# Modulation of a SwiGLU block folded on VectorE in 32-column blocks, and the recurrent mixer's prelude in the block of its main part

**Trace summary.** The page is one execution under the profiler, slowest core; times in us unless marked ns, Lnnn a source line. Parts: engine busy times, 40 slices in busy tenths (PEclk is TensorE's granted clock), DMA queues, the critical chain, the costliest instruction groups (busy, mean ns, idle before and its releaser), DMA issues. The chain is left out here.

```text
span 3663.0 us, 56717 instructions
## 1 busy us (share of the span) xinstructions
PE 3479.4 (95%) x22614; PEld 2828.1 (77%) x22614; DVE 1935.9 (53%) x2730; ACT 1188.3 (32%) x1733; POOL 378.8 (10%) x272
## 2 busy tenths in 40 slices
PE   5999998999999999998999999999989998979998
PEld 4888777878888788876678788887767787868886
DVE  6555466846554655465443433355667673454243
ACT  2222245423222322132342322233434543233231
POOL 1000003410000000010100000130103330020000
PEclk9999999999999999999999999999989998989999
DMA  5555322124554455421022223222110001212222
GB/s 226 185 184 181 118 76 80 47 98 178 185 187 149 161 183 194 161 91 64 1 86 97 86 92 111 87 85 87 61 39 6 8 6 65 97 58 96 92 94 74
DMA packets 103698, 382.69 MB, mean 104 GB/s; under 512 B 11360, under 2 KB 15072, under 8 KB 103136
## 3 DMA queue, kind: packets, MB, share of 16 engines
q1 hardware_dynamic: 103520, 380.14, 29.8%
HBM read 377.99 MB, written 2.10 MB: 104 GB/s over the span
## 5 line engine op out<-in xcount | busy, mean ns | idle before, releaser
L388 PE MATMUL bank<-h_hi,w_hi 128*128 128x512 f32 x2624 | 1037.7, 395 | 25.8 <-DVE w_lo L241 18.3
L390 PE MATMUL bank<-h_hi,w_lo 128*128 128x512 f32 x2624 | 1025.6, 391 | 0.0
L389 PE MATMUL bank<-h_lo,w_hi 128*128 128x512 f32 x2624 | 1025.2, 391 | 0.0
L241 DVE TENSOR_TENSOR w_lo<-w_raw,w_hi 128x1024 fp32r<-128x1024 f32 (+2 forms) x480 | 646.8, 1347 | 541.9 <-ACT w_hi L235 534.0
L235 ACT ACTIVATE w_hi<-w_raw 128x1024 fp32r<-128x1024 f32 (+2 forms) x480 | 526.5, 1097 | 374.5 <-PE bank L390 291.0
L388 PEld LDWEIGHTS bank<-h_hi,w_hi 128*128 128x128 f32 x2624 | 495.0, 189 | 143.1 <-DVE w_lo L241 23.7
L390 PEld LDWEIGHTS bank<-h_hi,w_lo 128*128 128x128 f32 x2624 | 494.5, 188 | 104.7
L389 PEld LDWEIGHTS bank<-h_lo,w_hi 128*128 128x128 f32 x2624 | 495.4, 189 | 101.6 <-issue 1.9
L388 PE MATMUL bank<-f_gu_hi,w_hi 128*128 128x512 f32 x704 | 279.1, 396 | 0.0
L389 PE MATMUL bank<-f_gu_lo,w_hi 128*128 128x512 f32 x704 | 278.2, 395 | 0.0
L390 PE MATMUL bank<-f_gu_hi,w_lo 128*128 128x512 f32 x704 | 278.1, 395 | 0.0
(11 more groups left out here) (605 smaller groups left out, 4614.7 us busy)
## 6 DMA issues: line engine op xcount, KB each, us to landing
ada_tiles<-in_ada SPq DMA_DIRECT2D x180, 512.0 KB, 4.2
w_raw<-in_gu SPq DMA_DIRECT2D x176, 512.0 KB, 4.2
w_raw<-in_dn SPq DMA_DIRECT2D x64, 704.0 KB, 4.1
w_raw<-in_w_ff SPq DMA_DIRECT2D x64, 512.0 KB, 3.5
w_raw<-in_w_hyb SPq DMA_DIRECT2D x36, 512.0 KB, 3.2
w_raw<-in_w_rkv SPq DMA_DIRECT2D x24, 512.0 KB, 3.5
w_raw<-in_w_attn SPq DMA_DIRECT2D x20, 512.0 KB, 3.5
ada_up<-in_ada SPq DMA_DIRECT2D x4, 2048.0 KB, 18.8
```

The lines of the kernel that those rows point to most:

```text
L241: K.nc.vector.tensor_tensor(K.w_lo[:, half, 0:kb * P], K.w_raw[:, slot, 0:kb * P], K.w_hi[:, half, 0:kb * P].bitcast(F32), ALU.subtract).t ...
L388: nc.tensor.matmul(K.ps[bank][:], wh, hi, start=start, stop=False)
L389: nc.tensor.matmul(K.ps[bank][:], wh, lo, start=False, stop=False)
L390: last_mm = nc.tensor.matmul(K.ps[bank][:], wl, hi, start=False, stop=stop)
```

**Starting point.**

| what | value |
|---|---|
| median of the timed runs | 3672.3 us |
| the profiled execution's own time / its span | 3664.77 us / 3663.0 us |
| mean granted TensorE clock | 0.974 |
| PE busy, DVE busy, ACT busy | 95%, 53%, 32% |
| granted clock, 200 to 400 us (a block with modulation) | 1.00, PE busy 200.00 of 200 us |
| granted clock, 3060 to 3250 us (no modulation) | 0.96, PE busy 182.54 of 190 us |
| PE waiting for the low part of a weight tile, 60 to 600 us | 8.1 us in 5 waits |

**Task.**

```python
c_act = jax.nn.silu(c)                      # [1, 1024]
for layer in range(DEPTH):
    mod = (c_act @ ada_w[layer] + ada_b[layer]).reshape(bsz, N_SUB, 3, D_MODEL)[:, :, :, None, :]
    def modulate(t, sub):
        return rms_norm(t, norm_g[layer, sub]) * (1.0 + mod[:, sub, 1]) + mod[:, sub, 0]
    h = modulate(x, 0)
    x = x + HALF_STEP * (1.0 + mod[:, 0, 2]) * swiglu(h, ...)
    ...
```

**Change tried.** After the eight additions of a turn, VectorE transposes `ada_acc` in blocks of 32x32 and sums each block's 32 columns into 16 numbers of each partition, which it keeps in `ada_parts` (`fold`). This stands before the evacuation of the turn's last tile. TensorE has its part once for each matmul stage, after its last turn: four matmuls with a 128x32 matrix that sums the four groups of 32 partitions (`reduce`), and VectorE adds the bias for the whole stage at once (`finish`). Readers of `mods` wait for `ada_out`. The recurrent mixer's two blocks become one, and the waits that the border between them made stand at the head of VectorE, GpSimd and TensorE.

```diff
+ADA_GU_TURNS = 2 * FC // RING
+BLK = 32
...
+    K.fold = K.consts[:, 3 * P:3 * P + BLK]
...
+                    if side and j == turn - 1:
+                        side.fold(dve, i)
                     if dve_evac:
                         dve_evac(dve, i, j, t, g0 + t + PRIMED + 1)
                     if side:
                         side.accumulate(dve, i, j)
+                        if last and j == turn - 1:
+                            side.finish(dve, n)
...
-                    if side and j == turn - 1:
-                        side.reduce(pe, i)
+                    if side and last and j == turn - 1:
+                        side.reduce(pe, n)
...
+        self.turned = K.at(f"ada_turned{group}", [P, S], F32, base + 5 * S * 4)
+        self.parts = K.at(f"ada_parts{group}", [P, ADA_GU_TURNS, S // BLK], F32, base + 6 * S * 4)
...
                 if n == 0:
+                    dve.wait_ge(K.ada_turned.sem, K.ada_turned(2 * i))
                     ins = v.tensor_scalar(self.acc[:], block, c, None, ALU.mult)
                 else:
                     dve.wait_ge(K.ada_step.sem, K.ada_step(8 * i + n))
                     ins = v.scalar_tensor_tensor(self.acc[:], block, c, self.acc[:], ALU.mult, ALU.add)
                 ins.then_inc(K.ada_step.sem, 1)
-        if j == 3:
-            dve.wait_ge(K.ada_mm.sem, K.ada_mm(i + 1))
-            at = 4 * (self.group + i)
-            v.tensor_tensor(K.mods[:, bass.ds(at, 4)], K.ps[7][:, 0:4], K.cols[:, bass.ds(K.cols_at["ada_b"][0] + at, 4)],
-                            ALU.add).then_inc(K.ada_out.sem, 1)
-
-    def reduce(self, pe, i):
+
+    def fold(self, dve, i):
+        K, v = self.K, self.K.nc.vector
+        dve.wait_ge(K.ada_step.sem, K.ada_step(8 * i + 8))
+        v.transpose(self.turned[:], self.acc[:]).then_inc(K.ada_turned.sem, 1)
+        dve.wait_ge(K.ada_turned.sem, K.ada_turned(2 * i + 1))
+        v.tensor_reduce(self.parts[:, bass.ds(i, 1), :], self.turned[:].rearrange("p (o b i) -> p o b i", o=1, i=BLK), AX_X, ALU.add).then_inc(K.ada_turned.sem, 1)
+
+    def finish(self, dve, turns):
         K = self.K
-        pe.wait_ge(K.ada_step.sem, K.ada_step(8 * i + 8))
-        pe.wait_ge(K.ada_out.sem, K.ada_out(i))
-        for m in range(4):
-            last = K.nc.tensor.matmul(K.ps[7][:, m:m + 1], self.acc[:, m * P:(m + 1) * P], K.ones[:, 0:1], start=True, stop=True)
+        at, n = 4 * self.group, 4 * turns
+        ada_b = K.cols_at["ada_b"][0]
+        dve.wait_ge(K.ada_mm.sem, K.ada_mm(1))
+        K.nc.vector.tensor_tensor(K.mods[:, at:at + n], K.ps[7][:, 0:n], K.cols[:, ada_b + at:ada_b + at + n], ALU.add).then_inc(K.ada_out.sem, 1)
+
+    def reduce(self, pe, turns):
+        K = self.K
+        pe.wait_ge(K.ada_turned.sem, K.ada_turned(2 * turns))
+        pe.wait_ge(K.ada_out.sem, K.ada_out(0))
+        parts = self.parts[:, 0:turns, :].rearrange("p t (m b) -> p (t m) b", b=P // BLK)
+        for b in range(P // BLK):
+            last = K.nc.tensor.matmul(K.ps[7][b * BLK:(b + 1) * BLK, 0:4 * turns], K.fold, parts[:, :, b], start=True, stop=True)
         last.then_inc(K.ada_mm.sem, 1)
 
     def advance(self, turns):
@@ -497,8 +517,8 @@
         self.group += turns
         self.turn += turns
         K.ada_base += 2 * turns
-        for c, per in ((K.ada_step, 8), (K.ada_mm, 1), (K.ada_out, 1)):
-            c.base += per * turns
+        for c, n in ((K.ada_step, 8 * turns), (K.ada_turned, 2 * turns), (K.ada_mm, 1), (K.ada_out, 1)):
+            c.base += n
...
+        if K.ada_out.base > 1:
+            dve.wait_ge(K.ada_out.sem, K.ada_out(0))
...
+        dve.wait_ge(K.ada_out.sem, K.ada_out(0))
         nc.vector.tensor_scalar(K.coef[:], gate, 1.0, half, ALU.add, ALU.mult).then_inc(K.coef_done.sem, 1)
...
+            sp.wait_ge(K.ada_mm.sem, K.ada_mm(0))
...
             sp.dma_start(masks[:], d["rwkv_masks"]).then_inc(loaded, 16)
             for n, x in enumerate((w_lora, w_gate)):
                 sp.dma_start(x[:], d["w_lora"][0][:, n * P:(n + 1) * P]).then_inc(w_loaded[n], 16)
-            sp.wait_ge(loaded, 16)
...
-            nc.vector.memset(scan[:, 0:S // 2:L], 0.0)
-
-    def flat(x):
...
-    with nc.Block() as block:
+            nc.vector.memset(scan[:, 0:S // 2:L], 0.0).then_inc(ka_done, 1)
+            dve.wait_ge(ka_done, 3)
+            dve.wait_ge(loaded, 16)
+
+        @block.gpsimd
+        def _(pool):
+            pool.wait_ge(loaded, 16)
+
+        @block.tensor
+        def _(pe):
+            pe.wait_ge(loaded, 16)
+            pe.wait_ge(lora_act, 2)
...
-    out["consts"] = np.concatenate([masks[n] for n in CONSTANTS], axis=1).astype(np.float32)
+    out["consts"] = np.concatenate([masks[n] for n in CONSTANTS] + [row % BLK == np.arange(BLK)[None, :]], axis=1).astype(np.float32)
...
```

More of the change, by code:

```diff
@@ L195, in setup @@
     K.ada_loaded, K.ada_base = [K.sem(f"ada_loaded{i}") for i in range(2)], 0
-    K.ada_step, K.ada_mm, K.ada_out = K.count("ada_step"), K.count("ada_mm"), K.count("ada_out")
+    K.ada_step, K.ada_turned, K.ada_mm, K.ada_out = K.count("ada_step"), K.count("ada_turned"), K.count("ada_mm"), K.count("ada_out")
     K.sq_done, K.sq_added = K.count("sq_done"), K.count("sq_added")
@@ L214 @@
 CONSTANTS = ["ident", "ones", "causal"]
-NCONST = len(CONSTANTS) * P
+NCONST = len(CONSTANTS) * P + BLK
 def col(K, name, i=0, n=1):
@@ L2674, in rwkv, with _ @@
     with nc.Block() as block:
+        @block.sync
+        def _(sp):
+            sp.dma_start(masks[:], d["rwkv_masks"]).then_inc(loaded, 16)
+            for n, x in enumerate((w_lora, w_gate)):
+                sp.dma_start(x[:], d["w_lora"][0][:, n * P:(n + 1) * P]).then_inc(w_loaded[n], 16)
+        @block.scalar
+        def _(act):
+            nc.scalar.activation(lora[0:HD, 0, :], lora[0:HD, 0, :], ACT.Tanh).then_inc(lora_act, 1)
+            nc.scalar.activation(lora[:, 1, :], lora[:, 1, :], ACT.Sigmoid).then_inc(lora_act, 1)
+        @block.vector
+        def _(dve):
+            nc.vector.tensor_scalar(ka1[:], col(K, "k_a", 0, 8), -1.0, 1.0, ALU.mult, ALU.add).then_inc(ka_done, 1)
+            nc.vector.memset(scan[:], 1.0).then_inc(ka_done, 1)
+            dve.wait_ge(ka_done, 2)
+            nc.vector.memset(scan[:, 0:S // 2:L], 0.0).then_inc(ka_done, 1)
[8 more added lines that the diff above has]
+            pe.wait_ge(lora_act, 2)
         @block.sync
```

**Effect.** The kernel now needs 1.2% less time.

| | before | changed |
|---|---|---|
| median | 3672.38 us (3671.93 to 3673.05, 4 runs) | 3628.64 us (3627.22 to 3632.52, 4 runs) |
| ratio | | 0.9882, 95% interval 0.9865 to 0.9900 |
| profiled execution's time / span | 3664.77 / 3663.0 us | 3629.27 / 3627.5 us |
| mean granted clock | 0.974 | 0.973 |
| PE busy, DVE busy | 3479.4, 1935.9 us | 3448.0, 1990.7 us |

The kernel is 43.7 us faster (3672.38 - 3628.64). The two profiled spans differ by only 35.5 us. The profiled execution of the kernel before (3664.77 us) was a short one: 23 later executions of the same kernel took 3663.90 to 3676.45 us with a median of 3672.89.

A forecast was written before the change was run, and what follows sets the result against it. The prediction took TensorE to be the bound in the three SwiGLU blocks with modulation. 41 us of products less 5.5 coming back, net 36, and 0.6 at the mixer took 3672.3 to about 3635.5 us, range 3631 to 3643.

The forecast's parts named there:

- TensorE was the bound and the one-column products were its cost: Three SwiGLU blocks with modulation: four one-column products at each turn's end cost TensorE 0.92 us, 41 us over 45 turns.
- 5.5 us come back for the six sets that stay: Six matmul stages: each keeps one set of products, priced like an old one at 0.92 us; net gain 36 us.
- The fold hides on VectorE: Each turn's added transpose and 128x512 reduction fit VectorE's 2.68 us idle time, hidden even at 2.5 us.
- The merged block gives 0.6 us: Recurrent mixer's start: TensorE starts 1.3 us after ScalarE's last activation; still waiting for the masks' load, 0.6 us counted.
- the sum itself: Whole kernel: 3672.3 less 36 for the products and 0.6 for the mixer's border gives about 3635.5 us.
- The clock as the way to slower: Modulated stages, 1,130 us: clock granted 0.96, not 1.00, adds 45 us, giving 3680; slower by over 0.2% had chance 0.02.

**Why the prediction was right about the products and wrong about the total.**

**TensorE was the bound and the one-column products were its cost: right.** The forecast took 0.92 us for each set of four products at the end of a turn (the rows it names give 0.90: 22.70 less 21.8). A turn went from 22.70 to 21.80 us, and with such products put back in every turn, the fold staying, it was 22.75 us and the kernel took 3678.33 us, 49.7 more, of which 45 sets at 0.93 are 42. This is the main cause of the 43.7 us: 39 sets of products left TensorE's stream, at 0.93 us each 36.3 us.

**5.5 us come back for the six sets that stay: mis-sized.** A new set was priced like an old one, 0.92 us; at the end of the first gate and up stage it takes 0.49. Three such stages give 1.2 us more (96 matmuls across that end take 22.59 us, not 22.98). At the ends of the down stages nothing is left of it: from the last matmul of the first one to the first of the next stage it takes 7.36 us where it took 7.03, with a granted clock of 0.71 over this stretch where it was 0.82.

**The fold hides on VectorE: right.** A transpose of 0.70 us and a reduction of 0.69 lie in 2.68 us of idle time, 1.21 of which remain.

**The merged block gives 0.6 us: mis-sized.** TensorE starts 0.18 us earlier, as the mixer's loads still end the wait. Alone, the merged block gave 3673.59 us where the kernel before took 3672.89, no difference; the fold without it took 3629.08.

**The step that failed is the sum itself, which stopped at the edited stages.** It put the change of every other stage at nothing. The recurrent mixer's main part, whose code did not change, became 6.3 us shorter by the means of three traces each: it took 335.2 us before, 339.4 with the merged block alone and 338.4 with wider constants alone, against 332.0 in the changed kernel, 329.7 with the fold alone and 332.4 with the fold and the products put back. In it TensorE stood still for 11.1, 13.0 and 12.2 us in gaps that no semaphore ends, and for 4.5, 5.5 and 5.9 us in the kernels with the fold.

**Those gaps are waits for instructions, and the position of TensorE's code decides how long they are.** Fewer products are fewer instructions ahead of the mixer, and so they moved its code. 25 idle products at the start of the kernel before, about 100 instructions, made it 8.5 us faster (3665.38 us against 3673.83) and cut the gaps to 5.5 us; 39 at the start of the changed kernel made it 14.1 us slower (3642.77 us against 3628.64) and brought the gaps to 13.6 us. Nothing else was edited in these two. That the gaps are waits for instructions is read from the traces: all 96 in eight kernels end 1.2 to 1.6 us after a packet of instructions came in, where only 17 of 278 other waits do. Each kernel fetches 65 packets of 16 KB in the mixer, so a shift changes only which instructions lie in which packet. Why one position costs more than another isn't shown. The Trainium skill, page "Runtime: NRT & Kernel Launch", section "Instruction fetch mechanics", says that instructions are loaded in blocks of 16 KiB, 256 instructions, and that crossing a block costs little, "mostly hidden". The packets' size agrees, and 50 of the 65 leave no gap in the kernel before; the other 15 cost 11.1 us of the mixer's 335.2.

**What the traces leave open.** The three blocks with modulation, each from its first weight-tile matmul to that of the stage behind it, take together 1156.4, 1157.7 and 1158.3 us in three kernels without the fold, and 1124.1 and 1123.5 us in two with it: 33.7 us less by the means, not the 37.5 of 36.3 and 1.2. Part of what is missing is the slower pace of the down matmuls at their new place in SBUF (22.48 us for 96, not 22.40) and the longer norm behind each down stage. With the mixer's 6.3 us this makes 40.0 of the 43.7 us. The other 3.7 aren't placed; single stages scatter as much from trace to trace (the weight-tile matmuls ahead of the mixer took 305.4 to 310.6 us).

**The clock as the way to slower: didn't happen.** From 200 to 400 us the granted clock was 1.00 in both kernels.

One caution belongs to the comparison of traces: the two spans differ by 35.5 us, near the forecast's 36.6, but the profiled execution of the kernel before was at the low end of its spread.

**What to carry to other kernels.**

Tiny products between full tiles cost their weight loads and passes in the bounding engine's stream; price them by the distance of starts around them, and move the sum to an engine that idles there. When an edit changes how many instructions an engine's program has, look at every later stage with dense small instructions: compare the gaps with no releaser, look whether a packet of instructions came in shortly before each ends, and move the code by some instructions in an idle stretch before crediting the edit. Before summing spans of two single traces, know how far executions of one kernel scatter.

**What the runs showed of the hardware that wasn't expected.**

- The same mixer code took 329.7 to 332.6 us in four kernels and 335.2 to 339.4 in four others. Moving TensorE's code alone changed it from one to the other, both ways; the granted clock in its middle was 1.00 in both the kernel before and the changed one.
- A stage can outrun the supply of its instructions: a gap in the mixer is up to 1.9 us long and ends 1.2 to 1.6 us after a packet of 16 KB has come in.
- Moving the SBUF operands by 128 bytes a partition changed the pace of 128x512 matmuls from 22.40 to 22.49 us for 96, where the moving operand lies in the moved part; those with `h_hi` and `h_lo`, which lie ahead of the constants and didn't move, kept 21.76.
- A block-wise 32x32 transpose of 128x512 f32 took 0.70 us on VectorE, as much as an addition of that size (0.69).
